# The projection of q in a hybrid DeltaNet layer: 144 instead of 256 columns per matmul

### Which function is being tuned?

```
h = h + 0.5 * swiglu_ffn(rmsnorm(h), ...)          # first FFN
n = rmsnorm(h); proj = n @ w_in                    # q | k | v | gates | gMLP | ...
qkv = silu(causal_depthwise_conv(qkv, conv_w))     # 4 taps: position t needs t-3 .. t
q, k, v = split(qkv); q = l2norm(q); k = l2norm(k) # 8 heads of 128
o = gated_delta_rule_chunked(q, k, v, beta, log_alpha)   # state runs over all earlier positions
...                                                # branch B, merge, projection
h = h + 0.5 * swiglu_ffn(rmsnorm(h), ...)          # second FFN, then a final rmsnorm
```

### What does the change do?

The units of q compute the last 144 of 512 columns instead of the last 256. The number of matmuls, their weights and all that reads the result are as before (OWN is 128, HALF is 512).

```diff
                 b = split_of[n][0]
                 m = AB if u.kind == "ab" else P
-                part = slice(HALF // 2 if u.kind == "q" else 0, HALF)
+                part = slice(HALF - OWN - 16 if u.kind == "q" else 0, HALF)
                 hi, lo = (t[b][:, 0:slot_width(n)].rearrange("p (k m) -> p k m", m=m) for t in (his, los))
                 o = acc[u.u % NACC][0:m, part]
```

### What does the profiler show before the change?

One profiled execution on the slowest core, in us unless ns is written; L12 is line 12 of the kernel. 1 busy time (PEld: TensorE's weight loads), 2 busy tenths in 40 slices (PEclk: granted clock), 3 DMA queues, 4 the chain that ended last, 5 costly groups with the idle time before them and its releaser, 6 DMA issues.

```text
span 1505.7 us, 25771 instructions; the slowest of 8 cores (1483.9 to 1505.7 us)
## 1 busy us (share of the span) xinstructions
PE 1392.0 (92%) x10938; PEld 1131.9 (75%) x10938; DVE 797.1 (53%) x1269; ACT 654.3 (43%) x982; POOL 240.2 (16%) x134
## 2 busy tenths in 40 slices
PE   4999999999999899999999999999779879978997
PEld 3888888888787777877887887777678657756765
DVE  4443444345676754444453455568635173437886
ACT  5232232233476424224423323456334756555775
POOL 1000000000572000000000000233224455640000
PEclk9999999999999999999999999999878768988998
DMA  4333333333422222222222221223123344547896
GB/s 138 114 97 96 98 98 98 98 91 84 155 84 70 84 85 59 83 75 81 71 85 72 71 75 55 76 76 93 57 86 88 112 139 134 162 145 248 286 325 211
DMA packets 47345, 167.76 MB, mean 111 GB/s; under 512 B 5280, under 2 KB 5424, under 8 KB 47232
## 3 DMA queue, kind: packets, MB, share of 16 engines
q1 hardware_dynamic: 45648, 161.04, 35.1%
q0 software_dynamic: 1296, 4.56, 1.0%
q10 hardware_dynamic: 288, 0.52, 0.1%
HBM read 165.58 MB, written 0.52 MB: 110 GB/s over the span
## 4 chain that ended last, share of the span: by engine, by line
PE 78%; DVE 8%; ACT 6%; DMA 5%; issue 2%; POOL 0%; POOLq 0%; SPq 0%; DVEq 0%; ACTq 0%
PE acc L1234 21%; PE acc L1235 20%; PE acc L1236 20%; DMA w_raw<-in_w_gu 2%; DVE w_lo L798 2%; ACT w_hi L515 2%; PE acc L1254 2%; PE acc L1255 2%; PE acc L1256 2%; PE aux L1391 2%; PE aux L1381 1%; PE aux L1433 1%; DMA w_raw<-in_w_dn 1%; DVE dn_TTc L992 1%; PE aux L1341 1%
## 5 line engine op out<-in xcount | busy, mean ns | idle before, releaser
L515 ACT ACTIVATE w_hi<-w_raw 128x1024 fp32r<-128x1024 f32 (+2 forms) x308 | 320.8, 1046 | 668.9 <-PE acc L1236 569.7
L1234 PE MATMUL acc<-xh,w_hi 128*128 128x512 f32 (+2 forms) x1040 | 417.6, 402 | 26.0 <-DVE w_lo L798 13.2
L1235 PE MATMUL acc<-xl,w_hi 128*128 128x512 f32 (+2 forms) x1040 | 405.6, 390 | 0.0
L1236 PE MATMUL acc<-xh,w_lo 128*128 128x512 f32 (+2 forms) x1040 | 405.5, 390 | 0.0
L488 POOL TENSOR_TENSOR w_lo<-w_raw,w_hi 128x1024 fp32r<-128x1024 f32 (+1 forms) x90 | 211.9, 2364 | 1100.7 <-ACT w_hi L515 1100.4
L798 DVE TENSOR_TENSOR w_lo<-w_raw,w_hi 128x1024 fp32r<-128x1024 f32 (+1 forms) x218 | 260.8, 1203 | 78.5 <-ACT w_hi L515 77.5
L1234 PEld LDWEIGHTS acc<-xh,w_hi 128*128 128x128 f32 (+1 forms) x1040 | 200.6, 193 | 72.6 <-issue 19.2
L1236 PEld LDWEIGHTS acc<-xh,w_lo 128*128 128x128 f32 (+1 forms) x1040 | 200.6, 193 | 40.9
L1235 PEld LDWEIGHTS acc<-xl,w_hi 128*128 128x128 f32 (+1 forms) x1040 | 201.0, 193 | 39.9 <-issue 2.8
L1234 PE MATMUL acc<-hh,w_hi 128*128 128x512 f32 x352 | 140.7, 400 | 0.0
L1235 PE MATMUL acc<-hl,w_hi 128*128 128x512 f32 x352 | 138.0, 392 | 0.0
(11 more groups left out here) (287 smaller groups left out, 1701.6 us busy)
## 6 DMA issues: line engine op xcount, KB each, us to landing
w_raw<-in_w_gate SPq DMA_DIRECT2D x44, 512.0 KB, 3.5
w_raw<-in_w_up SPq DMA_DIRECT2D x44, 512.0 KB, 3.5
w_raw<-in_w_gu SPq DMA_DIRECT2D x44, 512.0 KB, 5.6
w_raw<-in_w_mix SPq DMA_DIRECT2D x40, 512.0 KB, 4.0
w_raw<-in_w_down SPq DMA_DIRECT2D x32, 512.0 KB, 3.5
w_raw<-in_w_dn SPq DMA_DIRECT2D x22, 512.0 KB, 5.6
w_raw<-in_w_k SPq DMA_DIRECT2D x16, 512.0 KB, 3.6
w_raw<-in_w_v SPq DMA_DIRECT2D x16, 512.0 KB, 3.6
```

What stands on the lines that cost most here:

```text
L515: A(his[b][:, 0:w], raws[r][:, 0:w], ACT.Copy).then_inc(w_hi_done, 1)
L1234: MM(o, hi[:, k, :], a[:, k, part], start=(k == 0), stop=False)
L1235: MM(o, hi[:, k, :], z_[:, k, part], start=False, stop=False)
L1236: last = MM(o, lo[:, k, :], a[:, k, part], start=False, stop=(k == kt - 1))
```

### How fast was the old version?

| what | value |
|---|---|
| time before, median of 3 runs | 1509.06 us (1505.3 to 1510.09) |
| profiled execution, its own time | 1507.91 us |
| its span on the slowest core, core 5 | 1505.7 us |
| TensorE matmul, busy | 1392.0 us (92%) |
| TensorE weight load, busy (overlaps the matmuls) | 1131.9 us (75%) |
| VectorE, ScalarE, GpSimd, busy | 53%, 43%, 16% |
| share of the chain that ended last: TensorE, VectorE, ScalarE, DMA | 78%, 8%, 6%, 5% |
| mean granted TensorE clock of core 5 | 0.947 |

### What was predicted before the run?

The prediction took TensorE to bound the stretch where q is computed. Narrow q matmuls at the plain fp32 rate add 40 us, gaps and a shorter slow clock take back perhaps 8 us, giving 1541 us, range 1502 to 1552 us.

### Did it help?

Run time stayed within half a per cent, up by 0.42%.

| | before | after |
|---|---|---|
| median of 20 runs each | 1508.07 us | 1513.22 us |
| ratio, with its 95% interval | 1 | 1.0042 [1.0031, 1.0054] |
| profiled execution, slowest core: span | 1505.7 us | 1510.1 us |
| TensorE matmul, weight load: busy | 1392.0, 1131.9 us | 1389.7, 1126.7 us |

The ratio, and the means over all cores given further down, leave out the executions in which the cores of one die ran at a lower granted clock and took some per cent longer, while the medians are over all 20; so the ratio is not their quotient.

The account below looks back on a forecast made before the run.

Parts of the forecast that it names:

- TensorE bounds the stretch: Where q is computed, TensorE is busy almost throughout (37.05 of 37.80 us), so a q matmul's cost goes almost whole into the end.
- the rate of the narrow stream: In the q matmuls, fp32r at 144 columns falls to the plain fp32 rate: 69 us, 40 us more than now.
- a fallback by half: In the q matmuls, 144 columns at twice the price are almost 256: near 1510 us; no chance of its own.
- The way to the other side: Q matmul columns paid one by one: 19 us in all, waits leave 6 us gain, 1503 us; faster by over 0.3%: 0.21.
- a quarter of the matmuls at the lower clock: Of 192 q matmuls, 48 run at the lower clock and 144 at the higher, from the 327 to 339 ns mean.
- longer work shorten the slow phase: In the q units, the slow clock passes sooner under longer work; with TensorE's gaps this takes back perhaps 8 us.
- the gaps of TensorE: TensorE's gaps between the stages around the q units; with a sooner end of the slow clock, perhaps 8 us back.

### Why was the prediction wrong in its size, and right in its direction by luck?

**The measured cause.** The eight units of q (one for each head, 24 matmuls each) stand between stages of the delta rule, which are groups of smaller matmuls. With 144 instead of 256 columns the q matmuls still start 213 ns apart at the lower clock (1.2 GHz), and 112 instead of 120 ns apart at the full one (2.4 GHz), because the load of 128 weight columns sets that distance. What changed is the clock. In the stretch of the q units on core 0, the lower level lasts 32.7 us instead of 8.9 us, and the stretch takes 54.3 us instead of 48.6 us. These 5.7 us are nearly the whole result: ratio 1.0042 [1.0031, 1.0054], about 6 us of 1508. On two of the eight cores the effect was smaller: 21.4 and 21.5 us at the lower level, and a stretch of 50.4 us.

**"TensorE bounds the stretch" held.** In the stretch of the q units it waited for other engines for only 4.7 us on core 0 before and 3.1 us after, and the time added there reached the end: with 144 columns in the first four heads alone the mean time of a core rose by 5.6 us. (Core 0 of the profiled executions ended 9.8 us later after the change: 1.6 us less ahead of the stretch, 5.7 us more in it, 5.7 us more behind it. The time behind the stretch differs by up to 15 us between the cores of the execution before, so the last figure is not shown to come from the change.)

**The step that failed: the rate of the narrow stream.** The forecast let 144 columns fall back to the rate of plain fp32, 0.30 us a matmul, or 0.53 us at the lower clock, which made 40 us. Measured: 0.11 and 0.21 us. (The forecast's price for 256 columns at the higher clock, 0.13 us, was read on a core at 0.81; at the full level it is 0.12.) The argument rested on plain fp32 passes of 128 columns that cost as much as 256 columns of fp32r, and took that price for a price of streaming. It is also the price of the weight load: in the kernel before, a plain fp32 pass of a single moving column with 128 weight columns already took 0.81 / 8 = 0.10 us. That row was there to be read, and with it the floor. With 144 columns and half of the weight columns, the distance fell to 120 ns at the lower clock, exactly 144 columns at 1.2 GHz, and to about 67 ns at the full one. So there is no fallback at 144 columns, and the load is the floor. That the time rose all the same, as forecast, is luck: no matmul became slower at either level of the clock. Luck too is that a fallback by half, which the forecast mentioned at 1510 us, comes nearest to the measured time.

The Trainium skill, "TensorE: Matmul & The Clock Gate", section "LDWEIGHTS (loading the stationary operand)", gives a load of P columns as P / 1.2 in ns, which would be 107 ns for 128 columns and 53 ns for 64. The trace agrees at the full clock with 0.10 to 0.112 us for 128 columns; at the lower clock it shows 213 ns, and there the measurement decides.

**The way to the other side failed for the same reason.** This was the forecast's rival, in which columns are paid one by one. It paid 0.12 and about 0.09 us for a narrow matmul, 10 us less in all. Weight load was named in the prediction as something that stays, but no price was put on it. At the lower clock 256 columns and the load both take 213 ns, so there was nothing to win; at the full clock only 8 ns of 120 were.

**The clock was taken as given, and its change had the wrong sign.** The forecast kept a quarter of the matmuls at the lower clock and let longer work shorten the slow phase, which together with the gaps of TensorE was to give back 8 us. The kernel has more of them there: of the 192 q matmuls of core 0, 33 start at the lower level before and 76 after. That is 43 x (213 - 120) ns = 4.0 us more, less 116 x 8 ns = 0.9 us for those still at the full clock. Two delta-rule stages in the same phase take 2.5 us more (1.07 and 2.02 us before, 1.90 and 3.71 us after), smaller groups of the delta rule 2.4 us more, and TensorE's idle time in the stretch, most of it waits for VectorE and ScalarE, shrinks from 5.2 to 3.1 us. The sum is 5.9 us, against 5.7 measured.

**That it is the clock, and where it is lost, is shown by three kernels.** On the chip of these runs the mean time of a core was 1494.8 us before. With only the first four heads narrow the time was 1.005 [1.0029, 1.007] of before, the whole loss, with 32.6 us at the lower level and a mean of 1500.4 us. With only the last four narrow it was 1.0013 [0.9978, 1.0048], with 7.7 us and a mean of 1494.8 us, although as many matmuls were narrow. With 208 columns everywhere it was 0.9999 [0.9984, 1.0014], with 8.7 us and a mean of 1494.8 us, although its q matmuls stand the same 213 and 112 ns apart as with 144. The clock comes down before the first unit of q, in a phase where TensorE is busy 12.70 of 20 us and has gaps. The units of q are what follows: with 256 or 208 columns the level rises during the first of them on all eight cores; with 144 in that place it does not on six, and on the other two it rises in the first, falls again in the second and stays down for about 20.5 us. On core 0 it came back at about 1136 us, after two delta-rule stages of 16 matmuls each, though the q units around them were still narrow; in these executions the loss is limited to one slow phase.

**That narrow streams as such do it is refuted.** With 144 columns and half of the weight columns, the lower level lasted 8.9 us and the kernel took 0.9952 [0.9936, 0.9968] of before. What the two slow kernels share is streams of 144 columns behind full weight loads in the first units, where the clock is low. The profile does not count TensorE as less busy there: from 1105 to 1136 us on core 0 it was busy for 27.9 of 31 us after, at a clock of 0.50, and for 25.9 us before, at 0.86. The Trainium skill, "TensorE: Matmul & The Clock Gate", Part 1, has the clock follow how busy TensorE has been; for busy time as the profile counts it, these numbers do not bear that out. Which quantity the chip weighs was not measured, so why the clock stays down is open.

### What carries over to other kernels?

Before a stream of matmuls is narrowed, the distance between two of them should be compared with that of matmuls of one or few columns and the same weights: below it, columns cost nothing and saving them wins nothing. Here it was the number of weight columns that paid: with half of them (which leaves out half of q) the q stretch was 10 us shorter than before the change. Where TensorE has just come out of a stretch with gaps, a narrower stream behind full weight loads can keep the clock low for longer, so the granted clock has to be read by stretch and not as a mean of the kernel: on core 0 the mean moved only from 0.964 to 0.952.

### What did the runs show that was not expected?

Fp32r matmuls of 144 columns cost 144 cycles at 1.2 GHz (120 ns) once their weights have 64 columns; no penalty for so narrow a stream was seen. The weight load of 128 columns follows the granted clock, 213 ns at the lower level and about 112 ns at the full one. And of the 32.7 us that the clock stayed low in the q stretch, the 31 us from 1105 on had TensorE counted as busy for 27.9 us, more than in the same window before the change.
